# Sliding attention on TensorE: the outputs of a step moved two weight chunks later and joined to the run of a later step

**Trace summary.** The page is one execution under the profiler, slowest core; times in us unless marked ns, Lnnn a source line. Parts: engine busy times, 40 slices in busy tenths (PEclk is TensorE's granted clock), DMA queues, the critical chain, the costliest instruction groups (busy, mean ns, idle before and its releaser), DMA issues.

```text
span 1346.6 us, 27266 instructions
## 1 busy us (share of the span) xinstructions
PE 1327.3 (99%) x10213; PEld 1300.1 (97%) x10213; DVE 822.6 (61%) x1240; ACT 621.4 (46%) x889; POOL 99.2 (7%) x140
## 2 busy tenths in 40 slices
PE   7999999999999999999999999999999999999999
PEld 7998989988999989999999999999999999999999
DVE  7767888888756469655444556444556444565443
ACT  7674666666534457434333434333343333344331
POOL 0031001111513203000000000000000000000000
PEclk9999999999999999999999999999999999999999
DMA  9687445674955964554545454554554554544543
GB/s 381 256 229 254 134 141 185 193 229 163 375 174 157 292 223 145 186 180 159 173 159 169 156 171 154 175 171 158 169 157 154 178 165 164 165 161 165 172 161 128
DMA packets 75420, 251.87 MB, mean 187 GB/s; under 512 B 8348, under 2 KB 17392, under 8 KB 74704
## 3 DMA queue, kind: packets, MB, share of 16 engines
q1 hardware_dynamic: 59184, 215.49, 48.0%
q0 software_dynamic: 15888, 35.07, 8.3%
q10 hardware_dynamic: 288, 0.48, 0.1%
HBM read 238.00 MB, written 13.63 MB: 187 GB/s over the span
## 4 chain that ended last, share of the span: by engine, by line
PE 87%; DVE 6%; ACT 3%; DMA 2%; issue 2%; SPq 0%; ACTq 0%; DVEq 0%
PE g L521 82%; PE m L521 4%; DMA raw<-in_stream 2%; ACT arena L997 2%; DVE wlo L1482 1%; DVE arena L1468 1%; ACT whi L1015 1%; DVE arena L1465 1%; DVE b_lo L1468 0%; DMA arena<-in_memT 0%; DVE a_lo L1468 0%; DVE small L1748 0%; PE m L746 0%; DVE arena L1461 0%; ACT b_hi L997 0%
## 5 line engine op out<-in xcount | busy, mean ns | idle before, releaser
L1482 DVE TENSOR_TENSOR wlo<-raw,whi 128x1024 fp32r<-128x1024 f32 x388 | 474.3, 1232 | 361.7 <-ACT whi L1015 350.1
L1015 ACT ACTIVATE whi<-raw 128x1024 fp32r<-128x1024 f32 x388 | 408.1, 1060 | 473.6 <-PE g L521 444.3
L521 PE MATMUL g<-a_hi,whi 128*128 128x288 f32 x1632 | 354.9, 299 | 0.9 <-ACT a_hi L997 0.9
L521 PE MATMUL g<-a_lo,whi 128*128 128x288 f32 x1632 | 349.4, 295 | 0.0
L521 PE MATMUL g<-a_hi,wlo 128*128 128x288 f32 x1632 | 348.2, 295 | 0.0
L521 PE MATMUL g<-b_hi,whi 128*128 128x288 f32 x1344 | 289.1, 297 | 1.6 <-DVE arena L1465 1.5
L521 PE MATMUL g<-b_lo,whi 128*128 128x288 f32 x1344 | 287.8, 295 | 0.0
L521 PE MATMUL g<-b_hi,wlo 128*128 128x288 f32 x1344 | 287.0, 295 | 0.0
L521 PEld LDWEIGHTS g<-a_hi,whi 128*128 128x128 f32 x1632 | 260.7, 188 | 7.0 <-issue 4.0
L521 PEld LDWEIGHTS g<-a_hi,wlo 128*128 128x128 f32 x1632 | 261.6, 187 | 0.0
L521 PEld LDWEIGHTS g<-a_lo,whi 128*128 128x128 f32 x1632 | 261.5, 188 | 0.0
(11 more groups left out here) (181 smaller groups left out, 698.3 us busy)
## 6 DMA issues: line engine op xcount, KB each, us to landing
raw<-in_stream SPq DMA_DIRECT2D x388, 512.0 KB, 3.5
arena<-in_state_C POOLq DMA_DIRECT2D x8, 512.0 KB, 6.1
out_s_C<-arena POOLq DMA_DIRECT2D x8, 512.0 KB, 3.5
arena<-in_kdT POOLq DMA_DIRECT2D x8, 512.0 KB, 14.7
arena<-in_cache_mem_v POOLq DMA_DIRECT2D x8, 512.0 KB, 8.9
arena<-in_xT SPq DMA_DIRECT2D x4, 576.0 KB, 8.4
arena<-in_memT SPq DMA_DIRECT2D x4, 512.0 KB, 7.2
arena<-in_x_prompt SPq DMA_DIRECT2D x2, 1024.0 KB, 9.8
```

The source lines that it names most:

```text
L521: return pe.matmul(out, lhsT, rhs, start=start, stop=stop, skip_group_check=True)
L1015: act.activation(whi[:, s], raw[:, s], ACT.Copy).then_inc(sem["hi_done"], 1)
L1482: dve.tensor_tensor(wlo[:, s], raw[:, s], f32(whi[:, s]), SUB).then_inc(sem["chunk_split"], 1)
```

**Timings so far.**

| what | value |
|---|---|
| time, median of 3 (lowest, highest) | 1349.22 us (1348.20, 1349.96) |
| span of the profiled execution | 1346.6 us |
| PE busy | 1327.3 us (99%) |
| DVE busy | 822.6 us (61%) |
| ACT busy | 621.4 us (46%) |
| chain that ended last | PE 87%, DVE 6%, ACT 3%, DMA 2%, issue 2% |

**Task.**

```python
s = jnp.einsum('bnqhgd,bnkhd->bnhgqk', qg, k.astype(q.dtype)).astype(jnp.float32) * (D ** -0.5)
s = jnp.where(valid[None, :, None, None], s + bias[None], NEG)
p = jax.nn.softmax(jnp.concatenate([s, sink], axis=-1), axis=-1)[..., :Lk]
o = jnp.einsum('bnhgqk,bnkhd->bnqhgd', p.astype(v.dtype), v)
```

**Patch.** On PE, ACT and DVE alike, the outputs of step t-2 now stand first beside chunk 33+3t, then the scores of step t, then the turns of the probabilities of step t-1. Before, chunk 33+3t had the turns of t-1 and then the scores of t, and the outputs of t-1 stood beside chunk 34+3t. The outputs of step 7 stay beside chunk 58. `swa_scores` on PE now waits until DVE has the maxima of the step before. In `swa_probs` the wait for the output halves `a_hi` and `a_lo` stands between the four turns into `M[2]` and the two into `M[3]`, no longer ahead of all six.

```diff
         for t in range(9):
-            if t:
-                beside[33 + 3 * t].append(("swa_probs", t - 1))
+            if t > 1:
+                beside[33 + 3 * t].append(("swa_out", t - 2))
             if t < 8:
                 beside[33 + 3 * t].append(("swa_scores", t))
                 beside[34 + 3 * t] += [("swa_exp", t), ("swa_norm", t)]
             if t:
-                beside[34 + 3 * t].append(("swa_out", t - 1))
+                beside[33 + 3 * t].append(("swa_probs", t - 1))
+        beside[58].append(("swa_out", 7))
@@ PE: swa_scores
                 if t == 0:
                     pe.wait_ge(sem["act_once"], before["dpw_out"] + 1)
                     pe.wait_ge(sem["dve_once"], before["dpn_out"] + 1)
+                else:
+                    pe.wait_ge(sem["sw_max"], t)
@@ PE: swa_probs
                 if t == 0:
                     pe.wait_ge(sem["act_once"], before["da_hi"] + 4)
                     pe.wait_ge(sem["dve_once"], before["da_lo"] + 4)
-                else:
+                for i in range(4):
+                    pe.transpose(M[2][:, i * P:(i + 1) * P], sc[:, i * P:(i + 1) * P], ident)
+                if t:
                     pe.wait_ge(sem["a_hi"], t)
                     pe.wait_ge(sem["a_lo"], t)
-                for i in range(4):
-                    pe.transpose(M[2][:, i * P:(i + 1) * P], sc[:, i * P:(i + 1) * P], ident)
                 for i in range(2):
                     m = pe.transpose(M[3][:, i * P:(i + 1) * P], sc[:, 512 + i * P:512 + (i + 1) * P], ident)
                 m.then_inc(sem["prob_T"], 1)
```

**Predicted.** PE was taken to bound the kernel. Stalls of about 7.5 us, less 1.4 for merged runs and roughly 1.5 of old waits, gave about +4.5 us: 1353.5 us, range 1349.5 to 1357.5.

**Effect.** Change in run time: +0.89%.

The changed kernel took 1360.62 us (median of 4 runs, 1358.95 to 1362.26), beside 1348.71 us before (median of 4, 1347.69 to 1349.96): the ratio is 1.0089, with a 95% interval of 1.0077 to 1.0101. The profiled execution has a span of 1359.0 us, 12.4 us more than before.

What follows compares the result with a forecast made beforehand.

Steps and rivals of the forecast that it cites:

- The direction: Whole kernel: slower by over 0.2% at chance 0.67, within 0.2% at 0.25, faster by over 0.2% at 0.08.
- the stall forecast: At the last two turns of the merged runs, PE waits for DVE's low half of outputs: about 7.5 us in all.
- chunks 42 and 57 would be the worst: At these two runs DVE reaches the low half 4.8 and 4.5 us after run start; PE stalls 2.5 to 3 us each.
- The other five runs: Merged runs besides chunks 42 and 57: PE stalls 0 to 1.5 us, as the stall lets DVE catch up.
- The gain of merging the outputs into the next run: Seven output runs alone between weight chunks are merged, each saving near 0.2 us of entering and leaving: about 1.4 us.
- Old waits that fall away: Waits of the kernel before that the change removes, places not named: roughly 1.5 us gained.
- VectorE's own wait of about 0.6 us for the late turns: In each run DVE waits about 0.6 us for the two late turns before it may overwrite the scores.
- TensorE has no later idle time to win it back: After the attention steps, PE has no later idle time in which to win back the loss of about 4.5 us.

**Why the prediction was wrong.**

**Main cause of the outcome.** The kernel became 12 us slower (1360.62 against 1348.71 us) because the outputs now stand at the head of the same TensorE run whose last two turns write their bank. Those turns wait for VectorE's low half of the outputs, which VectorE reaches only behind a weight split: 10.2 us of wait in five places, against 0.7 us before. Two of these waits, 3.2 and 3.8 us, also brought TensorE's clock down to 1.2 GHz, for 3.9 us more. With the outputs moved to the end of the same run on all three engines, so that the late turns wait for the low half of three chunks ago, the kernel took 1349.29 us, beside 1348.84 us for the kernel before. The direction and the stall forecast were right. What failed is the price put on the stall, as idle time of 7.5 us and nothing else: the idle time was 10.2 us, and a slow clock behind it (3.9 us) and the restarts (0.8 us) had no term in the sum. So +4.5 us was forecast, for 1353.5 us in 1349.5 to 1357.5 us, and +12 us came.

**The stalls, forecast at about 7.5 us, were 10.2 us.** The forecast took the point where VectorE comes to the low half, 4.8 us after the start of TensorE's run at chunk 42 and 4.5 us at chunk 57, and took from it TensorE's work up to the late turns, 2.6 and 1.7 us. That gives 2.2 and 2.8 us, put at 2.5 to 3 us each. It left out the low half itself (0.42 us) and the step from its end to the waiting turn (0.14 us), 0.56 us at each wait, and VectorE came 0.4 to 0.5 us later than in the kernel before (5.24 and 4.93 us after the start). At chunk 42: 5.24 + 0.42 + 0.14 us, less about 2.6 us of outputs, scores and four turns, is 3.2 us, the wait measured. That chunks 42 and 57 would be the worst was right (3.21 and 3.77 us). The other five runs had 1.10, 0, 0.47, 1.65 and 0 us, 3.2 us in all where the sum leaves about 2 us; one lies above the 0 to 1.5 us given for each.

**The clock was left out.** The forecast priced a stall as idle time only. Behind the waits of chunks 42 and 57 pairs of weight matmuls started every 0.48 us, not every 0.27 us. That is the 3.9 us that the sum had no term for. With matmuls of no use in the two waits the clock stayed up there, and the kernel took 1358.55 us in spite of a new fall elsewhere. Nor had the sum a term for starting again after a wait, 0.16 us beyond the idle time listed, 0.8 us for five.

**The gain of merging the outputs into the next run, forecast at 1.4 us, was right in the changed order:** 0.24 us for each of seven runs, 1.7 us. But it depends on which matmuls are neighbours, not on the number of runs alone: the three chunks from one run to the next took 12.49 us with the outputs last, 12.30 us with the outputs first and 12.54 us before.

**Old waits that fall away, forecast at 1.5 us, were 1.2 us:** 0.69 us at chunk 45 and 0.5 us at chunk 46. The forecast did not say which it meant.

**VectorE's own wait of about 0.6 us for the late turns** was there, 0.43 to 0.93 us in each of six runs (4.4 us in all).

**That TensorE has no later idle time to win it back** held: the distance to the kernel before is 12.3 us at the outputs of step 7 (253.35 against 241.02 us) and 12.4 us at the end.

**What stays open.** The length of a wait alone does not tell whether the clock falls: 1.65 and 2.53 us did not bring it down in two kernels, 1.63 and 2.86 us did in two others. And no order tried was faster than the kernel before. VectorE, busy for 81 of 94 us of this stretch in the kernel before, holds TensorE at chunk 46, where mLSTM values are turned behind the maxima of an attention step. In the kernel before, the outputs of step 3 were done ahead of this wait; two chunks later they stand behind it, and with the outputs last the rest of the stretch took 1.1 us more while the wait ended 0.75 us sooner. The kernel whose late turns used another bank, and which leaves out the right values of the own-block probabilities, had no wait at these turns and still took 1352.1 us beside 1348.55 us, with a wait of 3.6 us at chunk 46. A fall of the clock ahead of the changed stretch, 1.4 us, is part of its profiled execution; its cause is open.

**What to carry to other kernels.**

When results in a shared PSUM bank are moved to just ahead of the next writer of that bank, follow the bank through every engine that empties it, each at the place in its own queue, and add the emptying instruction itself and the handover. Here the order within the run alone was worth 11 us (1360.62 us with the outputs first, 1349.29 us with them last). Price a stall of TensorE of some microseconds twice, as idle time and as slow matmuls behind it. And ask what the engine would meet next without the stall: here TensorE waits for VectorE at one point whatever the order, the outputs put off until behind that wait are no longer hidden by it, and the gain of 1.7 us was not seen in any time measured.

**What the runs showed of the hardware that was not expected.**

The turns started right behind a weight matmul at the pace of the weight matmuls (0.27 us, in the kernel before), while outputs and scores started 0.36 us behind one. On leaving, the first pair of weight matmuls took 0.37 us to the next behind outputs or scores and 0.34 us behind turns. The order inside a run of small matmuls moved a period of three chunks by 0.19 us (12.49 us with the outputs last, 12.30 us with them first).

The clock did not always fall in the wait. At chunk 42 the late turns started at 176.66 us, the first weight pairs still kept 0.27 us, and the pace dropped only from about 177.7 us, to come back at 181.35 us. At chunk 57 it fell in the middle of the wait of 3.77 us: the granted clock is 0.96 in 245.5 to 246.0 us and 0.50 from there on, and the late turns at 247.41 us were slow already.
